# Head square sums and shifted keys on GpSimd instead of TensorE

**Trace summary.** The page is one execution under the profiler, slowest core; times in us unless marked ns, Lnnn a source line. Parts: engine busy times, 40 slices in busy tenths (PEclk is TensorE's granted clock), DMA queues, the critical chain, the costliest instruction groups (busy, mean ns, idle before and its releaser), DMA issues.

```text
span 3119.2 us, 45296 instructions
## 1 busy us (share of the span) xinstructions
PE 3099.6 (99%) x16368; PEld 2659.7 (85%) x16368; DVE 1839.2 (59%) x2369; ACT 1465.8 (47%) x2274; POOL 719.0 (23%) x746
## 2 busy tenths in 40 slices
PE   8999999999999999999999999999999999999999
PEld 7888888888888888888888888889888888888887
DVE  5676655555555567665555555567686555555554
ACT  5454544444345545454453444552565434444443
POOL 1422241231411143042314150115030101001010
PEclk9999999999999999999999999999999999999999
DMA  6534565655655554455556465657433555555554
GB/s 241 189 142 164 189 219 189 219 189 188 219 189 211 192 187 152 164 182 213 192 188 219 185 219 189 224 213 275 171 120 142 189 199 189 195 192 188 189 188 162
DMA packets 66640, 598.04 MB, mean 192 GB/s; under 512 B 14320, under 2 KB 24816, under 8 KB 31424
## 3 DMA queue, kind: packets, MB, share of 16 engines
q1 hardware_dynamic: 54912, 588.17, 51.7%
q10 hardware_dynamic: 11184, 5.49, 0.7%
q0 software_dynamic: 400, 2.44, 0.2%
HBM read 577.93 MB, written 18.15 MB: 191 GB/s over the span
## 4 chain that ended last, share of the span: by engine, by line
PE 95%; DVE 2%; DMA 1%; ACT 1%; issue 1%; ACTq 0%; DVEq 0%
PE bank L671 93%; DMA urow<-us 1%; PE bank L783 1%; DVE w_lo L1723 1%; PE bank L942 0%; ACT w_hi L1209 0%; PE bank L831 0%; DVE sb L2243 0%; DMA par<-params 0%; DMA u<-urow 0%; DVE w_lo L1717 0%; DVE gbuf L2208 0%; DVE ks L2186 0%; ACT act_hi L1559 0%; DVE act_lo L2216 0%
## 5 line engine op out<-in xcount | busy, mean ns | idle before, releaser
L671 PE MATMUL bank<-xg,w_hi 128*128 128x512 f32 (+1 forms) x4256 | 1434.4, 385 | 1.7 <-issue 1.7
L671 PE MATMUL bank<-xg,w_lo 128*128 128x256 f32 (+1 forms) x4064 | 1142.8, 281 | 0.0
L671 PEld LDWEIGHTS bank<-xg,w_hi 128*128 128x128 f32 x4256 | 789.6, 188 | 168.4 <-issue 2.3
L1717 DVE TENSOR_TENSOR w_lo<-raw,w_hi 128x1024 fp32r<-128x1024 f32 x512 | 668.1, 1341 | 439.4 <-ACT w_hi L1220 439.1
L1220 ACT ACTIVATE w_hi<-raw 128x1024 fp32r<-128x1024 f32 x512 | 514.0, 1052 | 634.4 <-PE bank L671 634.4
L671 PEld LDWEIGHTS bank<-xg,w_lo 128*128 128x128 f32 x4064 | 765.4, 188 | 0.9
L671 PE MATMUL bank<-w_hi,act_hi 128*128 128x512 f32 x1920 | 752.5, 392 | 0.2 <-issue 0.2
L671 PE MATMUL bank<-w_hi,act_lo 128*128 128x512 f32 x1920 | 747.7, 389 | 0.0
L671 PE MATMUL bank<-w_lo,act_hi 128*128 128x512 f32 x1920 | 747.2, 389 | 0.0
L1723 DVE TENSOR_TENSOR w_lo<-raw,w_hi 128x1024 fp32r<-128x1024 f32 x510 | 626.0, 1234 | 170.4 <-ACT w_hi L1209 169.4
L1209 ACT ACTIVATE w_hi<-raw 128x1024 fp32r<-128x1024 f32 x514 | 514.4, 1052 | 174.8 <-PE bank L671 147.6
(11 more groups left out here) (346 smaller groups left out, 2014.9 us busy)
## 6 DMA issues: line engine op xcount, KB each, us to landing
raw<-stream SPq DMA_DIRECT2D x260, 2048.0 KB, 7.7
stabs<-ssm_tabs SPq DMA_DIRECT2D x8, 1176.0 KB, 9.7
rdo<-stabs SPq DMA_DIRECT2D x8, 768.0 KB, 7.3
ssm_bc<-smat SPq DMA_DIRECT2D x8, 640.0 KB, 11.7
raw<-stream SPq DMA_DIRECT2D x4, 1024.0 KB, 8.6
stabs<-ssm_f SPq DMA_DIRECT2D x8, 512.0 KB, 10.8
drv<-stabs SPq DMA_DIRECT2D x8, 512.0 KB, 5.6
trig<-stabs SPq DMA_DIRECT2D x8, 408.0 KB, 5.9
```

Source lines behind the costliest of these rows:

```text
L671: return pe.matmul(o, a, b, start=start, stop=stop, skip_group_check=True)
L1717: dve.tensor_tensor(flat_lo[j][:, 1024 * h:1024 * h + 1024], flat_raw[r][:, 2048 * j + 1024 * h:2048 * j + 1024 * h + 1024], flat_hi[j][:, ...
```

**Old kernel.**

| | us |
|---|---|
| median of three runs | 3117.68 (3112.34 to 3120.33) |
| span of the profiled execution | 3119.2 |
| TensorE busy | 3099.6 (99%) |
| VectorE busy | 1839.2 (59%) |
| ScalarE busy | 1465.8 (47%) |
| GpSimd busy | 719.0 (23%) |
| TensorE's share of the chain of waits | 95% |

**Computes.**

```python
def diff_mixer(q, k, v, lq1, lk1, lq2, lk2, subln, lam_init):
    ...
        w = (p[0] - lam * p[1]).astype(v.dtype)
        o = jnp.einsum('bhqk,bhkd->bhqd', w, v)
        return rms_norm(o, subln) * (1.0 - lam_init)
...
def second_block(x, meta_tokens, ...):
        ...
        k = _rmsnorm(k, k_norm_g[l])
        attn = _sliding_window_attention(q, k, v, attn_sinks[l])
```

```python
def mla_mixer(c_q, c_kv, k_rope, q_norm, kv_norm, w_uq, w_ukv):
    q = (rms_norm(c_q, q_norm) @ w_uq).reshape(b, s, HA, A_NOPE + A_ROPE)
    q = jnp.concatenate([q[..., :A_NOPE], apply_rope(q[..., A_NOPE:], pos)], axis=-1)
    kr = apply_rope(k_rope[:, :, None, :], pos)
    ...
```

**Modification.** The products `sums` and the copies after them are gone. GpSimd does a `partition_all_reduce` of each head's squares straight into `ostd`, placed in its program between `ssm_powers` and the rotation of the keys. ScalarE takes the root after the fills of step 12 instead of in step 11. TensorE's `values`, which waited for the copied sum before it wrote a bank again, now waits for `osq`. In the second block GpSimd copies the key halves across the partitions after its `k2_high` memset, and the four small products with the two copies of ScalarE for each tile are gone.

```diff
@@ TensorE
-                def sums(h):
-
-                    pe.wait_ge(osq_ready, HB * l + h + 1)
-                    mm(bank[2 + h % 2][:, 256:512], ones[:], osq[:, h, :], True, True).then_inc(oss_done, 1)
...
                     elif 2 <= g < 2 + HB:
-                        pe.wait_ge(ostd_ready, 5 * l + g - 1)
+                        pe.wait_ge(osq_ready, HB * l + g - 1)
...
                     unit_step(j - 1, 0, MLA0)
-                    if j in (7, 9, 11):
-                        sums((j - 7) // 2)
...
                     for i in FILLS.get(s, ()):
-                        fill(i, (lambda: sums(3)) if s == 11 else None)
+                        fill(i)
...
-                if s in KSW:
-                    a = KSW.index(s)
-                    pe.wait_ge(v2t_out, 2)
-                    pe.wait_ge(kn_ready, a + 1)
-                    if a:
-                        pe.wait_ge(ks_ready, a)
-                    mm(bank[3][0:64, 0:L2], ident[:, 64:128], k2_own[:, a, 1, :], True, True)
-                    mm(bank[3][64:128, 0:L2], ident[:, 0:64], k2_own[:, a, 0, :], True, True).then_inc(ks_done, 1)
...
                     if t == 0:
-                        pe.wait_ge(ks_ready, 2)
+                        pe.wait_ge(v2t_out, 2)
...
             pe.wait_ge(kn_ready, 2)
+            pe.wait_ge(ks_ready, 4)
@@ ScalarE
-                def sums_out(h):
-
-                    act.wait_ge(oss_done, HB * l + h + 1)
-                    act.activation(ostd[:, h, :], bank[2 + h % 2][:, 256:512], ACT.Copy).then_inc(ostd_ready, 1)
...
                     if s == 11:
                         act.activation(scratch, eps, ACT.Sqrt)
-                        sums_out(3)
-                        act.wait_ge(ostd_ready, 5 * l + HB)
-                        act.activation(ostd, ostd, ACT.Sqrt, bias=eps, scale=1.0 / P).then_inc(ostd_ready, 1)
...
                         for i in FILLS.get(s, ()):
                             fill_out(i)
+                    if s == 12:
+                        act.wait_ge(ostd_ready, 5 * l + HB)
+                        act.activation(ostd, ostd, ACT.Sqrt, bias=eps, scale=1.0 / P).then_inc(ostd_ready, 1)
...
-                if s - 1 in KSW:
-                    a = KSW.index(s - 1)
-                    act.wait_ge(ks_done, a + 1)
-                    act.wait_ge(ssm_const, 2)
-                    act.activation(k2_low[0:64, a, :], bank[3][0:64, 0:L2], ACT.Copy)
-                    act.activation(k2_high[64:128, a, :], bank[3][64:128, 0:L2], ACT.Copy).then_inc(ks_ready, 1)
@@ GpSimd
                 ssm_powers(l, high_keys)
+                for h in range(HB):
+                    pool.wait_ge(osq_ready, HB * l + h + 1)
+                    pool.partition_all_reduce(ostd[:, h, :], osq[:, h, :], P, RADD).then_inc(ostd_ready, 1)
                 pool.wait_ge(evac_done, evacuated(T0 + ROT))
                 pool.tensor_tensor(rkt[:, 0, :], kr_raw, table("cos"), ALU.mult).then_inc(krt_ready, 1)
...
             pool.memset(k2_high[:], 0.0).then_inc(ssm_const, 1)
+            pool.wait_ge(ssm_const, 2)
+            for a in range(2):
+                pool.wait_ge(kn_ready, a + 1)
+                pool.tensor_copy(k2_low[0:64, a, :], k2_own[64:128, a, 1, :]).then_inc(ks_ready, 1)
+                pool.wait_ge(ks_ready, 2 * a + 1)
+                pool.tensor_copy(k2_high[64:128, a, :], k2_own[0:64, a, 0, :]).then_inc(ks_ready, 1)
+                pool.wait_ge(ks_ready, 2 * a + 2)
```

More of the change, by code:

```diff
@@ L394, in build @@
         osq_ready = sem("osq_ready")
-        oss_done = sem("oss_done")
         ostd_ready = sem("ostd_ready")
@@ L440, in build @@
         kn_ready = sem("kn_ready")
-        ks_done = sem("ks_done")
         ks_ready = sem("ks_ready")
@@ L498, in build @@
         U0, K0, V0, Q0, SLOTS = 0, 8, 10, 12, 20
-        KSS, VT2, KSW = (11, 12), (14, 15), (16, 17)
+        KSS, VT2 = (11, 12), (14, 15)
         GELU_SQ, GELU_TANH, GELU_HIGH = 14, 15, 16
@@ L879, in _, with fill @@
                 tiles += [([flat[1][:, QT * 768 + 128 * t:QT * 768 + 128 * t + 128]], QT) for t in range(HA)]
-                def fill(p, between=None):
+                def fill(p):
                     i = FILL_ORDER[p]
@@ L896, in fill @@
                         for n in (2 * i, 2 * i + 1):
-                            if n % 2 and between is not None:
-                                between()
                             ws, j0 = tiles[n]
@@ L997, in _ @@
                         if w == 0:
-                            pe.wait_ge(ostd_ready, 5 * l + HB)
+                            pe.wait_ge(osq_ready, HB * l + HB)
                             pe.wait_ge(olo_ready, OTHERS * l + HC)
@@ L1441, in _ @@
                     unit_step(j - 1, 0, MLA0)
-                    if j in (8, 10):
-                        sums_out((j - 8) // 2)
                 fill_out(1)
-                sums_out(2)
                 def normed_high(h):
```

**Effect.** Slower: a run takes 1.2% more time than it did.

| | before | after |
|---|---|---|
| median, us | 3117.77 (3112.34 to 3120.33) | 3152.95 (3150.74 to 3153.55) |
| profiled execution's span, us | 3119.2 | 3151.6 |

The changed kernel is slower by 35.2 us: the ratio is 1.0115, with a 95% interval of 1.0101 to 1.0129. Each side has four runs.

A forecast was written before the change was run, and what follows sets the result against it. TensorE, busy for 99% of the span, was taken as the bound: 3117.7 - 8 for removed work + 2 x 18 for waits on the rotation = 3146 us. Predicted 3145 us, 8 times in 10 between 3130 and 3155.

The forecast's parts named there:

- The removed products count in full: TensorE, both blocks: 4.8 us of products with ones, 1.4 of key shifts, at most 2.0 of idle time; about 8 off.
- The fourth head's square comes too late: GpSimd, layer 0: the square ends at 201.1 us, but the rotation, 23.9 us long with 2.2 of slack, started at 192.5.
- The stand after an all-reduce: GpSimd before the rotation: 9.2 us with nothing to wait for; without it, waits still 9 us a layer, 3128 us total.
- The root of the head norms, taken a step later, stalls nobody: ScalarE, a step later: the root finds its sums ready, so ScalarE does not stall; no time added.
- The key copies on GpSimd cost nothing: Second block: the key copies have idle time on GpSimd and add no time.
- Nothing gives the wait back: TensorE is the bound before and after its wait for the rotation, so the 18 us a layer count in full.
- The waits: TensorE before the rotary scores: rotation ends near 234.5 us, wanted near 216.5; 18 us in each of two layers.

**Why the prediction was right, and where its sizes were off.**

The prediction said slower, 3145 us, between 3130 and 3155; the kernel took 3152.95, against 3117.77 before. The main cause is the one that it named: the rotation of keys and queries on GpSimd, which TensorE's next scores need, came to stand behind the all-reduce of the fourth head's squares. TensorE, which had not waited there, now waits 14.67 and 14.85 us, 29.5 of the 32.4 us by which the two spans differ. The removal of the products gave back 4.3 us. With only a wait for the fourth head's square put in front of the rotation, and nothing else changed, the kernel took 3135.12 us against 3118.93; with an all-reduce of 16 columns behind this wait, 3147.07; with that all-reduce moved some 40 us ahead of the rotation and no wait, 3118.68.

- **The removed products count in full**, about 8 us off: this missed by 3.9 us. Where 4.8 us of products with ones were counted, 3.3 came off, and only 2.6 of that by the products themselves: a pair is busy for 0.60 us, but the next product stood only 0.43 us behind its start, and behind the second head's pair TensorE now waits 0.27 us for VectorE instead. The other 0.7 us are small waits that became shorter. Of the 3.4 us in the second block, the key products and the idle time before them, only 1.0 came off. The step that failed is that TensorE bounds every stretch, its products filling the chain of waits around the change. Its busy share of 99% is an average. In some 25 us around the key products the chain of waits of the kernel before (2215.0 to 2239.6 us) already ran through VectorE's and ScalarE's work on the gate and the keys; with the products gone TensorE waited 2.4 us for the query tiles.
- **The fourth head's square comes too late** for the rotation to follow it: right. It ends 18.3 us before TensorE is ready for the rotary scores (198.1 and 216.4), and the rotation alone takes 23.9.
- **The stand after an all-reduce**, in which GpSimd runs nothing though the profile shows nothing that it waits for, was taken as 9.2 us from one row of the trace before. It came, and the size was 7.1 and 7.3 us. An all-reduce of 256 columns was estimated at 2 us and took 1.8. So the wait is 23.9 + 7.1 + 1.9 + 0.1 - 18.3 = 14.7 us, where 18 was forecast. The Trainium skill, GPSIMD Engine Reference, section 2.1 Instruction dispatch, says that the first call to a freshly loaded kernel of GpSimd pays a code load of approximately 6 us with no instruction in the profile. The stand ahead of the all-reduce of 16 columns, where it was placed early, agrees with that in size, 5.96 and 5.82 us; ahead of the four all-reduces that the kernel before itself makes it was 7.6 to 9.1. That the stand behind an all-reduce has the same cause is an inference, which no run here tested.
- **The root of the head norms, taken a step later, stalls nobody**: right for ScalarE, which found the sums ready, and wrong for what stands behind it. The root now comes before two copies of ScalarE and the first reciprocal (1.75 us) before a low part that VectorE makes, and TensorE waits 1.18 us for this in each layer: 2.4 us that the sum did not have.
- **The key copies on GpSimd cost nothing**: nothing in the traces speaks against it. They end at 2260.9 us, and TensorE's waits behind them are for VectorE's query tiles.
- **Nothing gives the wait back**: right, and more was lost. The prediction had no term for the clock. Behind the wait TensorE's granted clock was 0.50, 1.2 GHz, for its first 6 us of work in layer 0, and the stretch from the first rotary scores to the third took 8.30 and 7.30 us in place of 5.21: 5.2 us.

The waits, sized too long by 36 - 29.5 = 6.5 us, and the saving that was sized too high and the two losses that were left out, 3.9 + 2.4 + 5.2 = 11.5 us, partly cancel, and that 3145 came so near is in part luck. Together they turn the forecast 28 us into 33, where the two profiled executions differ by 32.4. The medians differ by 35.2 us; the 3 us between lie within the scatter of the kernel before, whose runs went from 3112.3 to 3122.4.

**What to carry to other kernels.**

When work is moved to an idle engine, look at what that engine does next and who needs it: here 48 us of idle time lay before the rotation, but the last of the moved work's inputs came only after their end (201.1 us against 192.5), and the slack behind was 2.2 us against a rotation of 23.9. Put an all-reduce of GpSimd where idle time follows it, not in front of a chain that another engine waits for. And a small product on the engine that bounds the kernel is worth something only in stretches where that engine is the bound: 1.0 us came off where 3.4 were counted. Even there it is worth the time from its start to the next product's, 0.43 us, and not its duration, 0.60.

**What the runs showed of the hardware that was not expected.**

- The stand behind an all-reduce does not follow its width: 7.42 and 7.70 us after 16 columns, 7.07 and 7.26 after 256; in the kernel before 9.2 and 8.3 after 512, but 9.65 after the first one of the kernel, which itself took 0.44 us. The all-reduce itself took 0.44 to 0.58 us at 16 columns, 1.8 to 2.1 at 256, 4.0 to 4.1 at 512. With idle time behind it the stand is not seen.
- Several all-reduces in a row, with idle time between them, show it once: each of the four started when its input came, and the stand stood only before the first ordinary operation.
- After a wait of 6.8 us TensorE came back at half clock. These are stretches of the kernel before with only the wait for the fourth head's square added (bounds, length, busy us and instructions of PE, PEld, DVE, ACT, POOL, then the granted clock, the DMA share and GB/s):

```profile
225.42:228.00 2.58, 2.58 (x8) 2.31 (x9) 0.00 (x0) 0.00 (x0) 0.00 (x0) 0.50 0.03 6
228.00:231.00 3.00, 3.00 (x16) 2.61 (x16) 2.61 (x6) 1.64 (x6) 0.00 (x0) 0.92 0.00 0
```

  The Trainium skill, TensorE: Matmul & The Clock Gate, section "What's actually happening", says that the throttled state is the default and activity releases it. The traces agree: 0.50 after waits of 6.8 and 14.7 us, and near full clock again after some us of products.
- The length of a wait does not tell what the clock costs: 1.6 and 1.6 us behind waits of 6.8, 2.9 and 2.1 behind waits of 6.5 and 6.6 (with the fourth head's sum back on TensorE), 3.1 and 2.1 behind 14.7 and 14.9.
- The kernel before has such stretches too, which slices of 78 us on its page do not show. First the kernel before, then the same with an all-reduce of 16 columns added some 40 us ahead of the rotation:

```profile
17.00:20.00 3.00, 3.00 (x11) 2.54 (x10) 3.00 (x5) 3.00 (x4) 0.00 (x0) 0.50 0.98 416
...
2133.00:2138.00 5.00, 5.00 (x26) 5.00 (x25) 4.96 (x6) 1.92 (x2) 3.30 (x3) 0.50 0.73 190
2138.00:2143.00 5.00, 5.00 (x24) 5.00 (x24) 4.93 (x10) 0.40 (x1) 3.56 (x4) 0.50 0.76 257
```

```profile
2133.00:2138.00 5.00, 5.00 (x44) 5.00 (x44) 4.96 (x6) 1.80 (x3) 3.37 (x3) 1.00 0.71 180
2138.00:2143.00 5.00, 5.00 (x43) 5.00 (x42) 4.93 (x10) 1.02 (x2) 3.79 (x4) 1.00 0.89 299
```

  Both kernels had waited 2.5 us for the DMA of `u` just before. In the first the clock fell 1.5 us after TensorE had resumed, in the second it did not fall, and the same products took 4.7 us less (2131.36 to 2143.19, and 2131.09 to 2138.18). So a part of the scatter between executions of one kernel lies in the clock: the shortest of the 13 runs of the kernel before, 3112.5 us, had a mean granted clock of 1.000, the others 0.997 to 0.999.
